# A two-layer decoder trunk with expert gathers: the first norm ahead of the S5 sines, V gathers ahead of U, and each round's ranking begun earlier

## The chip, the cores and the metric

The kernel runs on one core of one Trainium2 chip. The metric is the device time of one execution in microseconds (us), as the median of several runs. Five engines work in parallel, each through its own list of instructions in order: TensorE (PE; its weight loads are shown as PEld), VectorE (DVE), ScalarE (ACT), GpSimd (POOL) and SyncE (SP), which only issues transfers here. Sixteen DMA engines carry the transfers. The engines wait for each other by semaphores.

## The reference

The input is x, 512 tokens of width 1024, in float32. Layer 0 projects the normed input and feeds a gated linear recurrence (HGRN2, 4 heads) and a complex diagonal state space model (S5); layer 1 is a gated DeltaNet with 8 heads. After each mixer stands an expert layer (PEER), which makes most of the traffic:

```python
q = (xt @ w_q).reshape(n_tok, PEER_HEADS, 2, PEER_DHALF)
scores = jnp.einsum('thcd,ckd->thck', q, sub_keys)
top_s, top_i = lax.top_k(scores, PEER_TOPK)
cand_s = (top_s[:, :, 0, :, None] + top_s[:, :, 1, None, :]).reshape(n_tok, PEER_HEADS, n_cand)
sel_s, sel_pos = lax.top_k(cand_s, PEER_TOPK)
expert_id = jnp.take_along_axis(cand_e, sel_pos, axis=-1)
gate = jax.nn.softmax(sel_s, axis=-1)
...
act = gelu(jnp.einsum('td,tkd->tk', xb, u_tab[eb]))
return jnp.einsum('tk,tkd->td', gb * act, v_tab[eb])
```

Every token has 8 heads with 16 experts each, and every expert is one row of 1024 floats from a table U and one from a table V. A final norm ends the trunk. The S5 part needs, before its first state, the cosine and sine of its angles, their powers by doubling, and products of these with its B and C weights.

## The kernel before

**Rounds, steps and slots.** The expert layers are cut into 64 rounds (`ROUNDS`): 2 layers x 4 tiles of 128 tokens x 8 heads. A round has 16 steps (`TOPK`), one per chosen expert. A step gathers 128 rows of U, one for each token of the tile (512 KB), and 128 rows of V. VectorE multiplies the U rows with the tokens and sums (`dot`); when all 16 dots of a round are there, ScalarE takes the gelu, VectorE multiplies by the gate (`weights`), spreads the result (`spread`) and, after a matmul of TensorE (`spread_w`), writes diagonals (`diagonals`). TensorE then sums V rows with these diagonals, four experts at a time (`values`). So the V rows of round r are used during round r + 1, at slots 4, 8, 12 and at slot 0 of the one after.

Everything else is laid between these steps by hand. Each engine walks the same clock of slots (16 to a round; negative slots lie ahead of round 0), and the class `Paced` lets a part of the work go on when the slot that it names has come. A slot is no time: it only fixes the order in which one engine's instructions stand. The mixer of layer 0 for tokens 0 to 255 (g = 0) lies at slots -170 to 0, that for tokens 256 to 511 in the first rounds, and the mixer of layer 1 in rounds 17 to 29 and 33 to 45.

**The gathers.** GpSimd issues them in order (lines 555 to 561): at each step U of round r, then V of round r - 1. U has 6 buffers (`NU`), V 10 (`NV`). A U gather waits for the dot six before it (`u_free`), a V gather for the matmuls of the V rows ten before it (`v_free`). Step 0 of a round also waits for the ids, `ids_ready` for U and `vids_ready` for V.

**The ranking.** `route(g)` on VectorE finds the 16 best experts of one head of one tile in 18 pieces (two top-16 searches over 128 keys, one over 256 sums, then the ids, line 1814). In step k of round r one piece of `route(r + 1)` is done, two when k is even. Then `gates` stands at step 12 and `value_ids` at step 14; TensorE's `spread_ids`, a matmul that brings the ids into the order of V, stands at slot 13. The scores that `route` reads come from `query` (two chunks of weights) and `scores`, at the slot that `query_at` names and 4.5 slots later.

**The head of the kernel.** VectorE first builds masks (lines 1464 to 1482), among them a memset of `lanes0`, 2064 columns, and sums of the identity for `m8`, `bsel` and `place`. ScalarE then takes an exponent of the S5 steps, another of their products, one for the HGRN bounds, and two sines; then come `norm_squares(0)` and `norm_squares(1)`: the squares of tokens 0 to 255 and of 256 to 511, each followed by its root (Ln, then Exp with scale -0.5). TensorE sums the squares in between (`norm_sum`, line 572, twice, ahead of everything else). VectorE doubles the angles (`for m in range(8)`, lines 1528 to 1541), and only then scales the first tokens (`mixer_in(0)`, line 1488, into `hm`), after which TensorE's projections can begin (line 585). The products for B and C end with `ab_ready` (line 1592), for which TensorE's `pair_weights` (lines 695 and 699, slot -156) waits; the tables of powers follow.

Of the kernel before, what the change touches and what calls it, by code (L numbers as in the profile page):

```python
# [24 lines left out]
DC = D // P  # L25
# [21 lines left out]
ROUNDS = 2 * HEADS  # L47

# [32 lines left out]
def query_at(gi, q):  # L81

    return 16 * ((-2, 10, 30, 46)[gi] + q) + 5
# [136 lines left out]
def trunk(nc, xT, wall, glu_w, s5_b, s5_bt, s5_c, small, u_tab, v_tab, out):  # L220
    ctx = ExitStack()
    with ctx:
# [64 lines left out]
        halves = scr[:, :, :].rearrange("p a (b t) -> p (a b) t", b=2)  # L287
        turn_pair = cols[:, 480:512].rearrange("p (s w) -> p s w", w=2)
# [125 lines left out]
        def rcol(i, n, dt=F32):  # L414
# [29 lines left out]
            "const_pool", "masks_built", "sq_ready", "sum_ready", "root_ready", "hm_ready", "e_mm", "u_ready",  # L444
# [61 lines left out]
        def _(pool):  # L506
# [16 lines left out]
            pool.iota(col, [[1, P]], base=0, channel_multiplier=0).then_inc(s["const_pool"], 1)  # L523

# [25 lines left out]
            for r in range(ROUNDS + 1):  # L550
# [6 lines left out]
                for k in range(TOPK):  # L557
                    if r < ROUNDS:
                        gather_u(r, k)
                    if r:  # L560
                        gather_v(r - 1, k)
# [4 lines left out]
        def _(pe):  # L566
            def norm_sum(g):

                for k in range(DC):
                    if k % 4 == 0:  # L570
                        pe.wait_ge(s["sq_ready"], 2 * g + k // 4 + 1)
                    mm = pe.matmul(ps[2 + g][:, 0:GT], mean_d[:, :], halves[:, k, :], start=(k == 0), stop=(k == DC - 1))
                mm.then_inc(s["sum_ready"], 1)
# [3 lines left out]
            norm_sum(1)  # L577
# [178 lines left out]
            def head_in(g, hd):  # L756
# [3 lines left out]
                for j in range(4):  # L760
# [3 lines left out]
                    if j == 0 and g:  # L764
                        if hd:
                            pe.wait_ge(s["mixh_ready"], n)
                        else:
                            pe.wait_ge(s["u_ready"], 8)
                    if j >= 2:
# [263 lines left out]
            paced += [Paced(-156, pair_weights())]  # L1033
# [23 lines left out]
            for r in range(ROUNDS + 1):  # L1057
                done = r // PH - 1 if r % PH == 1 and r > PH else None
                for x in range(2 * TOPK):
# [3 lines left out]
                    if k == 2.5 and r:  # L1063
# [13 lines left out]
                    if k == 13 and r + 1 < ROUNDS:  # L1077
# [10 lines left out]
        def _(act):  # L1088
            own = Chain(act, s["act_own"])

            def norm_squares(g):

                act.wait_ge(x_loaded[g], 16)
                if g:
                    act.wait_ge(s["sum_ready"], g)
                for i in range(2):
                    act.activation(halves[:, 4 * i:4 * i + 4, :], h[:, 4 * i:4 * i + 4, own_tokens(g)],
                                   ACT.Square).then_inc(s["sq_ready"], 1)
                act.wait_ge(s["sum_ready"], g + 1)
                root = (trt, nrt)[g]  # L1100
                own.link(act.activation(root, ps[2 + g][:, 0:GT], ACT.Ln, bias=eps_col))
                act.activation(root, root, ACT.Exp, scale=-0.5).then_inc(s["root_ready"], 1)

            act.wait_ge(s["masks_built"], 1)
# [9 lines left out]
            norm_squares(0)  # L1114
            norm_squares(1)
# [271 lines left out]
            def out_rows(gi):  # L1387
# [9 lines left out]
                act.wait_ge(s["hm_ready"], 2)  # L1397
# [4 lines left out]
            paced += [Paced(-155.5, pair_weights())]  # L1402
# [50 lines left out]
        def _(dve):  # L1453
# [18 lines left out]
            dve.memset(lanes0, 0.0)  # L1472
            link(tt(mask32[:, :], sh.bitcast(F32), maskc[:, :], ALU.mult))
            dve.memset(place, 0.0)
            dve.tensor_reduce(m8, ident[:, :].rearrange("p (b i) -> p i b", i=8), AX.X, ALU.add)
            dve.tensor_reduce(bsel.rearrange("p (s j) -> p j s", s=4),
                              ident[:, :].rearrange("p (j s i) -> p j s i", j=4, s=4), AX.X, ALU.add)
            link(dve.tensor_reduce(rt[:, 0:8], ident[:, :].rearrange("p (i k) -> p i k", i=8), AX.X, ALU.add))
            for sub in range(4):
                m = dve.tensor_copy(place[:, sub, 8 * sub:8 * sub + 8], rt[:, 0:8])  # L1480
# [645 lines left out]
```

## Time and profile before

| | |
|---|---|
| median of 3 runs | 3164.28 us (3163.48 to 3164.44) |
| profiled execution, its own time | 3170.61 us |
| its span, first to last instruction | 3168.9 us |
| busy: PE, DVE, ACT, POOL | 2320.8, 2256.3, 743.0, 2177.4 us |
| mean granted TensorE clock | 0.855 of full speed |
| moved by DMA | 1189.17 MB, of it 1073.87 MB by the gathers |

Read it so: no engine is busy for more than three quarters of the span, while the gathers and the weights together keep the DMA engines loaded from the first gather to nearly the end. The page's line of GB/s by slice (a slice is 79.2 us) shows when the transfers run at their full rate. A view of waits says for whom an engine waited; a wait of an engine that is not the bound costs nothing by itself.

### The profile page before, as it was taken

Reading aid. Unit: us, or ns where it says so; the run is one execution under the profiler, and the core shown is the slowest. Engines: PE = TensorE matmul, PEld = TensorE weight load, DVE = VectorE, ACT = ScalarE, POOL = GpSimd, SP = SyncE. Lnnn points to the kernel's source line nnn. Section 1 sums busy time; section 2 is a strip of 40 time slices with the busy share of each in tenths; the row PEclk is TensorE's granted clock in tenths of the full one; section 3 lists DMA queues with packets and bytes.
Section 4 is the critical chain, followed back from the end, with each engine's and each line's share of the span. In section 5 each row is a group of like instructions: output and inputs, shape, how many; then the busy total and the mean of one; then the engine's idle time right before and its main releaser. Section 6 shows DMA issues by size and latency. Waiting matters only on the chain.

```text
span 3168.9 us, 33143 instructions
## 1 busy us (share of the span) xinstructions
PE 2320.8 (73%) x11320; PEld 1310.8 (41%) x11320; DVE 2256.3 (71%) x6178; ACT 743.0 (23%) x1272; POOL 2177.4 (69%) x2064
## 2 busy tenths in 40 slices
PE   7978798676656888887756889887756766555555
PEld 6767454332222655564412566664412322111111
DVE  7638878766667778777666777787676766777662
ACT  4412222120101443452101334443111110111000
POOL 0005777777777777777777767777777777777774
PEclk9889888887778899998977899998878877887778
DMA  4228999999999999999999999999999999999997
GB/s 158 67 66 325 409 388 409 387 409 409 409 409 402 408 400 405 401 403 354 407 409 409 409 400 390 409 409 393 389 409 409 409 410 409 408 407 406 404 404 291
DMA packets 330985, 1189.17 MB, mean 375 GB/s; under 512 B 36160, under 2 KB 42304, under 8 KB 330560
## 3 DMA queue, kind: packets, MB, share of 16 engines
q0 software_dynamic: 294912, 1073.87, 85.8%
q1 hardware_dynamic: 35904, 113.17, 9.5%
q8 instruction: 90, 1.47, 0.2%
q14 instruction: 79, 0.65, 0.1%
HBM read 1184.80 MB, written 2.10 MB: 375 GB/s over the span
## 4 chain that ended last, share of the span: by engine, by line
POOL 46%; issue 18%; PE 15%; DMA 15%; DVE 5%; ACT 1%; SPq 0%; POOLq 0%; ACTq 0%; DVEq 0%
POOL arena L545 24%; POOL arena L533 22%; DMA arena<-u_tab,cols 8%; PE ps L585 7%; DMA arena<-v_tab,cols 6%; PE ps L649 4%; DVE arena L1836 2%; PE ps L723 1%; DMA h<-xT 0%; PE ps L802 0%; PE ps L943 0%; DVE arena L1937 0%; PE ps L940 0%; PE ps L920 0%; DVE cols L1754 0%
## 5 line engine op out<-in xcount | busy, mean ns | idle before, releaser
L1836 DVE CUSTOM_DVE_ANT_0 arena<-arena 128x1024 f32<-128x1024 f32 x1024 | 1253.0, 1224 | 692.4 <-DMA arena<-u_tab,cols 687.8
L533 POOL DMA_INDIRECT arena<-u_tab,cols x1024 | 1056.6, 1032 | 642.8 <-DVE cols L1814 317.8
L545 POOL DMA_INDIRECT arena<-v_tab,cols x1024 | 1118.4, 1092 | 322.3 <-issue 292.7
L649 PE MATMUL ps<-arena,scr 128*32 128x512 f32 x4096 | 982.7, 752 | 444.3 <-DMA arena<-v_tab,cols 351.1
L585 PE MATMUL ps<-arena,wring 128*128 128x256 f32 x3200 | 778.2, 398 | 28.3 <-ACT arena L1312 15.7
L585 PEld LDWEIGHTS ps<-arena,wring 128*128 128x128 f32 x3200 | 622.1, 200 | 174.8 <-issue 57.5
L649 PEld LDWEIGHTS ps<-arena,scr 128*32 128x32 f32 x4096 | 166.4, 124 | 1046.5 <-DMA arena<-v_tab,cols 666.9
L635 PE MATMUL ps<-sel,scr 128*128 128x16 f32 x128 | 34.3, 347 | 237.2 <-DVE scr L1847 237.0
L1156 ACT ACTIVATE cols<-cols 128x16 f32<-128x16 f32 x64 | 13.8, 216 | 695.1 <-DVE cols L1836 694.9
L635 PEld LDWEIGHTS ps<-sel,scr 128*128 128x128 f32 x128 | 28.8, 277 | 284.6 <-DVE scr L1847 282.0
L1151 ACT ACTIVATE cols<-cols 128x16 f32<-128x16 f32 x64 | 19.7, 308 | 529.5 <-DVE cols L1780 529.3
L1836 DVE DVE_READ_ACCUMULATOR2_ANT cols<- 128x1 f32 x1024 | 84.5, 83 | 0.0
L920 PE MATMUL ps<-arena 128*128 128x128 f32 x448 | 65.5, 290 | 21.6 <-DVE arena L1950 19.2
L1156 ACT ACT_TABLE_LOAD x63 | 80.8, 1283 | 1.1
L920 PEld LDWEIGHTS ps<-arena 128*128 128x128 f32 x448 | 56.2, 195 | 50.7 <-DVE arena L1950 31.8
L1749 DVE MAX8 cols<-arena 128x8 f32<-128x128 f32 x256 | 61.5, 282 | 12.9 <-ACT arena L1138 12.7
L1754 DVE FIND_INDEX8 cols<-cols,arena 128x8 uint32<-128x128 f32 x256 | 69.8, 284 | 0.0
L1937 DVE SCALAR_TENSOR_TENSOR arena<-arena,consts 128x256 f32<-128x256 f32 x144 | 63.4, 481 | 2.6 <-ACT arena L1299 1.9
L1488 DVE SCALAR_TENSOR_TENSOR arena<-h,consts,rt 128x256 f32<-128x256 f32 (+1 forms) x96 | 36.8, 436 | 36.2 <-ACT rt L1180 31.1
L1357 ACT ACTIVATE arena<-ps 128x512 f32<-128x512 f32 x48 | 28.6, 597 | 142.0 <-PE ps L920 141.8
L1950 DVE COPY_PREDICATED arena<-arena,ps 128x512 f32<-128x512 uint32 x72 | 48.6, 723 | 12.5 <-PE ps L943 11.1
L943 PE MATMUL ps<-arena 128*128 128x128 f32 x384 | 51.2, 276 | 1.3 <-ACT arena L1357 1.1
(369 smaller groups left out, 2564.3 us busy)
## 6 DMA issues: line engine op xcount, KB each, us to landing
wring<-wall SPq DMA_DIRECT2D x200, 512.0 KB, 6.8
arena<-u_tab,cols POOLq DMA_INDIRECT x1024, 10.5
arena<-v_tab,cols POOLq DMA_INDIRECT x1024, 10.7
h<-xT SPq DMA_DIRECT2D x2, 1024.0 KB, 11.8
arena<-glu_w SPq DMA_DIRECT2D x2, 1024.0 KB, 12.4
out<-arena SPq DMA_DIRECT2D x4, 512.0 KB, 11.5
arena<-s_b SPq DMA_DIRECT2D x1, 512.0 KB, 9.3
arena<-s_bt SPq DMA_DIRECT2D x1, 512.0 KB, 10.0
```

The costliest lines, as they stand in the source:

```text
L533: pool.indirect_dma_start(out=uring[:, at % NU, :], out_offset=None, in_=u_tab, in_offset=bass.IndirectOffsetOnAxis(ap=ids[g % 2][:, k:k + ...
L545: pool.indirect_dma_start(out=vring[:, at % NV, :], out_offset=None, in_=v_tab, in_offset=bass.IndirectOffsetOnAxis(ap=vids[g % 3][:, k:k ...
L585: mm = pe.matmul(o, wring[:, n % NSLOT, k, :], rhs[k], start=(first and k == 0), stop=(k == DC - 1), skip_group_check=True)
L635: pe.matmul(ps[6][:, 0:TOPK], spw, bsel, start=True, stop=True).then_inc(s["w_mm"], 1)
L649: mm = pe.matmul(ps[4 + half][32 * j:32 * j + 32, :], wdiag[:, n, :], vring[:, at % NV, T * half:T * half + T], start=(g % PH == 0 and b = ...
L920: mm = pe.matmul(ps[2][:, tl(j)], negA[:, tl(j)], inv[:, tl(j)], start=(j == 0), stop=(j == 3), skip_group_check=True)
L943: mm = pe.matmul(ps[2][:, tl(j)], xs[:, tl(j)], invT[:, tl(j)], start=(j == 0), stop=(j == 3), skip_group_check=True)
L1156: act.activation(gelu[g % 2], dots[g % 2], ACT.Gelu).then_inc(s["gelu_ready"], 1)
L1749: m = dve.max(top_v[:, c, lo:lo + 8], keyed[:, c, :])
L1754: m = dve.max_index(top_i[:, c, lo:lo + 8], top_v[:, c, lo:lo + 8], keyed[:, c, :])
L1836: dve.tensor_tensor_reduce(uring[:, at % NU, :], uring[:, at % NU, :], xtok[:, g // PH % 2, :], 1.0, 0.0, ALU.mult, ALU.add, dots[g % 2][: ...
L1937: mm = stt(o, raw_in(i)[:, e, j:j + GT], conv_w[:, GH * i + 2 * p + e, j:j + 1], o, ALU.mult, ALU.add)
```

## The change

It has three parts.

**Head.** ScalarE takes the squares of tokens 0 to 255 before the second and third exponent and the sines; their root follows behind the sines. VectorE's sums of the identity move behind the angles, `lanes0` is cleared by GpSimd, and `mixer_in(0)` is done after the third of the eight rungs of the doubling, with a signal after each half. TensorE starts a projection when half of `hm` is there. The second norm becomes a paced part of its own: squares at slot -156.5 on ScalarE into a buffer of their own (`halves1`), the sum at -154 on TensorE into another bank (`ps[5]`), the root at -153.5.

**Gathers.** In a step, V of round r - 1 is issued ahead of U of round r. The first ten V gathers of round 0 are issued in steps 6 to 15 of round 0 instead of steps 0 to 9 of round 1.

**Ranking.** `route(r + 2)` is begun in step 11 of round r (`ROUTE_SLOT`) and goes on in round r + 1; whatever is left of `route(r + 1)` would be finished there. `gates` moves from step 12 to 10, `spread_ids` from slot 13 to 10.5 (not in round 0), `spread` from step 2 to 1, `spread_w` from 2.5 to 2, and most queries from slot 5 to slot 2 of their round.

```diff
+ROUTE_SLOT = 11
 def query_at(gi, q):
-    return 16 * ((-2, 10, 30, 46)[gi] + q) + 5
+    r = (-2, 10, 30, 46)[gi] + q
+    return 16 * r + (5 if r % 8 == 1 and r > 8 else 2)
...
+            pool.memset(lanes0, 0.0).then_inc(s["lanes_zero"], 1)
...
                 for k in range(TOPK):
+                    if r > 1 or (r and k >= NV):
+                        gather_v(r - 1, k)
+                    if r == 0 and k >= TOPK - NV:
+                        gather_v(0, k - (TOPK - NV))
                     if r < ROUNDS:
                         gather_u(r, k)
-                    if r:
-                        gather_v(r - 1, k)
...
             norm_sum(0)
-            norm_sum(1)
+
+            def second_norm():
+
+                norm_sum(1)
+                yield 0
...
                     if i == 0:
-                        pe.wait_ge(s["hm_ready"], g + 1)
+                        pe.wait_ge(s["hm_ready"], 2 * g + 1)
...
                     yield proj_at(g, ("u", i)) - proj_at(g, ("u", 0)) + 1.5
+                    if i == 0:
+                        pe.wait_ge(s["hm_ready"], 2 * g + 2)
...
                 pe.wait_ge(s["ab_ready"], 1)
-                pe.wait_ge(s["root_ready"], 2)
...
-            paced += [Paced(-156, pair_weights())]
+            paced += [Paced(-156, pair_weights()), Paced(-154, second_norm())]
...
-                    if k == 2.5 and r:
+                    if k == 2 and r:
                         spread_w(r - 1)
...
-                    if k == 13 and r + 1 < ROUNDS:
+                    if k == (13 if r == 0 else 10.5) and r + 1 < ROUNDS:
                         spread_ids(r + 1)
...
+            def second_norm():
+
+                squares(1)
+                yield 3
+                norm_root(1)
...
             act.activation(cols[:, 16:32], small_in("s5_ldt"), ACT.Exp).then_inc(s["s5_trig_exp"], 1)
+            act.wait_ge(s["const_pool"], 1)
+            act.wait_ge(s["masks_built"], 1)
+            squares(0)
             act.wait_ge(s["s5_theta"], 1)
...
             act.activation(cols[:, 432:448], cols[:, 432:448], ACT.Sin).then_inc(s["s5_trig"], 1)
-            norm_squares(0)
-            norm_squares(1)
+            norm_root(0)
...
-            dve.memset(lanes0, 0.0)
...
+                if m == 2:
+                    mixer_in(0)
...
+            nxt = route(1)
             for r in range(ROUNDS + 1):
-                nxt = route(r + 1) if r + 1 < ROUNDS else iter(())
...
-                    if r and k == 2:
+                    if r and k == 1:
                         spread(r - 1)
...
+                    if k == ROUTE_SLOT:
+                        for _ in nxt:
+                            pass
+                        nxt = route(r + 2) if r + 2 < ROUNDS else iter(())
                     next(nxt, None)
                     if k % 2 == 0:
                         next(nxt, None)
-                    if r + 1 < ROUNDS and k == 12:
+                    if r + 1 < ROUNDS and k == 10:
                         gates(r + 1)
```

## Rows read from the trace of the kernel before

**Rows 1.** Page, part 2: GB/s that the DMA engines moved, by slice.
```profile
GB/s 158 67 66 325 409 388 409 387 409 409 409 409 402 408 400 405 401 403 354 407 409 409 409 400 390 409 409 393 389 409 409 409 410 409 408 407 406 404 404 291
```

**Rows 2.** Waits of GpSimd: us in total, times, longest us.
```profile
POOL arena L533 <- DVE cols L1814: 317.8, 32, 244.3
...
POOL arena L545 <- PE ps L649: 29.5, 64, 4.0
```

**Rows 3.** Windows: us, busy of PE, PEld, DVE, ACT, POOL, clock, DMA share, GB/s.
```profile
24.00:28.00 4.00, 4.00 (x10) 3.15 (x11) 3.73 (x21) 1.93 (x2) 0.00 (x0) 0.50 0.01 4
...
247.00:327.00 80.00, 68.34 (x328) 50.90 (x327) 64.59 (x198) 19.25 (x33) 52.74 (x49) 0.91 0.96 366
407.00:447.00 40.00, 34.38 (x190) 22.06 (x194) 35.29 (x106) 13.08 (x17) 26.72 (x24) 0.79 0.96 368
...
1947.00:1987.00 40.00, 34.90 (x218) 26.29 (x219) 31.08 (x81) 15.44 (x34) 31.77 (x28) 0.91 0.99 373
1407.00:1507.00 100.00, 71.14 (x425) 41.68 (x426) 74.01 (x192) 32.13 (x62) 79.27 (x69) 0.88 0.97 361
```

**Rows 4.** Line 465, the first half of x (issued at 1.26): issue to landing.
```profile
DMA to landing us min/median/max: 8.5/8.5/8.5
```

**Rows 5.** Timeline of the head: start, us, engine, line, operation, idle before.
```profile
4.39 1.78 DVE L1472 MEMSET arena<- 128x2064 f32 x1 [0.38 <-issue]
...
8.40 0.22 ACT L1108 ACTIVATE cols<-cols 128x16 f32<-128x16 f32 x1 [0.46 <-DVE cols L1505]
...
10.26 1.99 ACT L1097 ACTIVATE scr<-h 128x1024 f32<-128x1024 f32 x2
...
10.58 0.17 DVE L1523 SCALAR_TENSOR_TENSOR cols<-cols 128x16 f32<-128x16 f32 x1
...
11.44 5.85 PE L572 MATMUL ps<-scr,mean_d 128*128 128x256 f32 x16 [11.44 <-ACT scr L1097]
...
17.32 0.47 ACT L1101 ACTIVATE rt<-ps,cols 128x256 f32<-128x256 f32 x1 [3.78 <-PE ps L572]
...
17.82 1.28 ACT L1102 ACT_TABLE_LOAD   x1
...
19.11 0.42 ACT L1102 ACTIVATE rt<-rt 128x256 f32<-128x256 f32 x1
...
22.25 3.26 DVE L1488 SCALAR_TENSOR_TENSOR arena<-h,consts,rt 128x256 f32<-128x256 f32 x8
...
23.75 6.53 PE L572 MATMUL ps<-scr,mean_d 128*128 128x256 f32 x16 [6.46 <-ACT scr L1097]
...
39.38 0.69 DVE L1592 TENSOR_TENSOR arena<-arena 128x512 f32<-128x512 f32 x1
...
47.38 1.04 PE L695 MATMUL ps<-ident,arena 128*128 128x128 f32 x8
...
69.96 0.43 DVE L1692 SCALAR_TENSOR_TENSOR arena<-arena 128x256 f32<-128x256 f32 x1 [10.16 <-ACT arena L1235]
```

**Rows 6.** Timeline of GpSimd: the first U gather of round 37.
```profile
1944.22 1.87 POOL L533 DMA_INDIRECT arena<-u_tab,cols  x1 [4.19 <-DVE cols L1814]
```

**Rows 7.** Timeline of the last rounds.
```profile
3117.19 0.94 POOL L533 DMA_INDIRECT arena<-u_tab,cols  x1 [0.30 <-issue]
3118.44 1.00 POOL L545 DMA_INDIRECT arena<-v_tab,cols  x1 [0.30 <-issue]
...
3128.95 3.49 PE L649 MATMUL ps<-arena,scr 128*32 128x512 f32 x10 [1.51 <-DMA arena<-v_tab,cols]
3129.38 0.29 DVE L1847 TENSOR_TENSOR scr<-cols,sel 128x128 f32<-128x128 f32 x1
...
3132.37 0.40 PE L635 MATMUL ps<-sel,scr 128*128 128x16 f32 x2
```

**Rows 8.** Round 34: the copy of the scores, and the dot of step 11.
```profile
1836.48 0.60 ACT L1138 ACTIVATE arena<-ps 128x512 f32<-128x512 f32 x1 [5.80 <-PE ps L610]
...
1837.99 1.23 DVE L1836 CUSTOM_DVE_ANT_0 arena<-arena 128x1024 f32<-128x1024 f32 x1 [1.74 <-DMA arena<-u_tab,cols]
```

More of the change, by code:

```diff
@@ L287, in trunk @@
         halves = scr[:, :, :].rearrange("p a (b t) -> p (a b) t", b=2)
+        halves1 = region(7296, DC, GT)
         turn_pair = cols[:, 480:512].rearrange("p (s w) -> p s w", w=2)
@@ L571, in norm_sum @@
                         pe.wait_ge(s["sq_ready"], 2 * g + k // 4 + 1)
-                    mm = pe.matmul(ps[2 + g][:, 0:GT], mean_d[:, :], halves[:, k, :], start=(k == 0), stop=(k == DC - 1))
+                    mm = pe.matmul(ps[(2, 5)[g]][:, 0:GT], mean_d[:, :], (halves, halves1)[g][:, k, :], start=(k == 0),
+                                   stop=(k == DC - 1))
                 mm.then_inc(s["sum_ready"], 1)
@@ L768, in head_in @@
                             pe.wait_ge(s["u_ready"], 8)
+                    if n == 1 and j == 1:
+                        pe.wait_ge(s["root_ready"], 2)
                     if j >= 2:
@@ L1089, in _, with squares, norm_root @@
             own = Chain(act, s["act_own"])
-            def norm_squares(g):
+            def squares(g):
                 act.wait_ge(x_loaded[g], 16)
-                if g:
-                    act.wait_ge(s["sum_ready"], g)
                 for i in range(2):
-                    act.activation(halves[:, 4 * i:4 * i + 4, :], h[:, 4 * i:4 * i + 4, own_tokens(g)],
+                    act.activation((halves, halves1)[g][:, 4 * i:4 * i + 4, :], h[:, 4 * i:4 * i + 4, own_tokens(g)],
                                    ACT.Square).then_inc(s["sq_ready"], 1)
+            def norm_root(g):
                 act.wait_ge(s["sum_ready"], g + 1)
                 root = (trt, nrt)[g]
-                own.link(act.activation(root, ps[2 + g][:, 0:GT], ACT.Ln, bias=eps_col))
+                own.link(act.activation(root, ps[(2, 5)[g]][:, 0:GT], ACT.Ln, bias=eps_col))
                 act.activation(root, root, ACT.Exp, scale=-0.5).then_inc(s["root_ready"], 1)
-            act.wait_ge(s["masks_built"], 1)
+            def second_norm():
+                squares(1)
+                yield 3
+                norm_root(1)
             act.wait_ge(s["small_loaded"], 16)
             act.activation(cols[:, 16:32], small_in("s5_ldt"), ACT.Exp).then_inc(s["s5_trig_exp"], 1)
+            act.wait_ge(s["const_pool"], 1)
+            act.wait_ge(s["masks_built"], 1)
+            squares(0)
             act.wait_ge(s["s5_theta"], 1)
@@ L1471, in _ @@
             dve.tensor_copy(bmask, sh.bitcast(F32))
-            dve.memset(lanes0, 0.0)
             link(tt(mask32[:, :], sh.bitcast(F32), maskc[:, :], ALU.mult))
[L1474 to L1480, printed above, removed]
-            link(m)
             dve.memset(m32.rearrange("p (c l) -> p c l", l=HC)[:, :, 0:1], 0.0).then_inc(s["masks_built"], 1)
@@ L1514, in _ @@
             dve.tensor_copy(sn, t1).then_inc(s["s5_theta"], 1)
+            fold = region(22528, 8)
+            dve.memset(place, 0.0)
+            dve.tensor_reduce(m8, ident[:, :].rearrange("p (b i) -> p i b", i=8), AX.X, ALU.add)
+            dve.tensor_reduce(bsel.rearrange("p (s j) -> p j s", s=4),
+                              ident[:, :].rearrange("p (j s i) -> p j s i", j=4, s=4), AX.X, ALU.add)
+            link(dve.tensor_reduce(fold, ident[:, :].rearrange("p (i k) -> p i k", i=8), AX.X, ALU.add))
+            for sub in range(4):
+                m = dve.tensor_copy(place[:, sub, 8 * sub:8 * sub + 8], fold)
             dve.wait_ge(s["lb_e"], 1)
@@ L1525, in _, with mixer_in @@
             link(ts(c1, t0, 1.0, None, ALU.add))
+            def mixer_in(g):
+                dve.wait_ge(s["root_ready"], g + 1)
+                if g:
+                    dve.wait_ge(s["e_mm"], 20)
+                for i in range(2):
+                    norm_apply(0, (trt, nrt)[g], h[:, :, own_tokens(g)], hm,
+                               range(4 * i, 4 * i + 4)).then_inc(s["hm_ready"], 1)
             for m in range(8):
@@ L1635, in states @@
                         dve.wait_ge(s["s5_pr"], n)
+                    else:
+                        dve.wait_ge(s["lanes_zero"], 1)
                     bu = heads2(drive_bank(g, st))
```

12 lines of the change are left out of this document (3 added, 9 removed).

## The prediction

> **What bounds the kernel now.** I read the page first. Its line of bandwidth by slice [rows 1] has two stages: three slices at 158, 67 and 66 GB/s, then about 409 in most slices from the fourth on. The second stage is the gathers: 2048 of them, 512 KB each. One takes 524,288 B / 409 GB/s = 1.28 us of the DMA engines, 2048 take 2625 us, and the weights streamed beside them take the rest. So from the first gather on, the DMA engines are the bound. Time can be won at four places only: the first gather comes earlier, the engines idle less at the start of the stream, they idle less inside it, or the tail is shorter.
>
> Second, GpSimd's waits [rows 2]. The first gather waits 244.3 us, for the first ids. Beside that GpSimd waited 317.8 - 244.3 = 73.5 us in 31 pieces for a round's ids, and 29.5 us for free V buffers. A wait of GpSimd costs only what the DMA engines idle once the gathers already queued have run out.
>
> Third, the windows, for what they idled [rows 3]. In the first 80 us of the stream the rate is 366, so (409 - 366)/409 x 80 = 8.4 us are lost. Windows of 20 us over the rest, read one after the other, show eight stretches below 409 that begin within 45 us of an ids wait; the first and the last stand in the rows (368 over 40 us: 4.0 us, 373 over 40 us: 3.5 us), and the eight add up to 18.5 us. Three more stretches have no ids wait ahead: 1407 to 1507 (361: 11.7 us) and two near 2200 (7.1 us). There GpSimd works without pause at slow gathers. In the other rounds an ids wait of 2 to 4 us leaves no trace in the rate.
>
> **The head.** Before, everything hangs on one order. ScalarE takes exponents, then sines, then the squares of tokens 0 to 255 at 10.26, which had landed at 1.26 + 8.5 = 9.8 [rows 4, 5]. TensorE sums them, waits until 23.75 for the second half of x, sums that for 6.5 us, and starts its projections near 30.1. Then five chunks of 3.5 us bring it to the transposes at 47.38 (line 695), which found their input ready at 39.38 + 0.69 = 40.1 [rows 5].
>
> After, step by step. The squares start at 9.8 and take 2.0, ending at 11.8. Both remaining exponents, the table load and the sines come behind them; the same pieces took from 8.40 to the first use of the sines at 10.58, 2.2 us. So VectorE goes on at 11.8 + 2.2 = 14.0 instead of 10.6: 3.4 later. That the memset of 1.78 left VectorE and the mask sums moved into its wait gains nothing, since both end before 9.8. Its chain of doublings (11.67 us for seven, 1.6 each, 0.5 ahead) reaches the third rung at 17.7. The root: TensorE starts at 10.9, 5.9 us, so Ln at 16.8 and the Exp ends 2.2 later, at 19.1 (before: 17.32 to 19.53). VectorE waits 1.5, scales tokens 0 to 255 for 3.3, and does five doublings: 30.5 against 25.5, 5.0 later. TensorE may begin its projections when half of them is scaled, near 20.9, nine us earlier. Five chunks later, by about 41 (up to 3 us for the slow clock included), it stands before line 695, whose input now comes at 40.1 + 5.0 = 45.1. It starts there 2.2 us earlier than before. But the second norm sum, once in front, now lies behind it: 16 matmuls, 3.5 us at full clock (half of the 6.5 at half clock). Net +1.3 us, and the wait of 4 us may drop the clock: after the pause ahead of 23.75 the granted clock was 0.50 [rows 3]. That costs up to 2.7 us more. Bounds: -2 (the second sum falls into a gap) and +6. I take +2. VectorE's lateness hides otherwise: it idles 10.16 us before 69.96 [rows 5]. What follows up to the first gather is mostly TensorE's own work, so the shift carries through.
>
> The row also shows a table load of 1.28 us between Ln and Exp, at 17.82. The Trainium skill (ScalarE: Activation LUTs, "Table sets: the hidden batching unit") says that one set holds both functions, so that Ln and then Exp need one load. By it the root would come 1.3 us earlier and my head would be +0.7; the trace does not agree, there are two loads.
>
> **Start of the stream.** V gathers 0 to 9 of round 0 are issued from step 6 of round 0, in place of round 1. They fill idle DMA time: at most 8.4 us less the first fill of about 2, so 6. But VectorE was busy 64.6 and TensorE 68.3 of these 80 us [rows 3], and ten V transfers (12.8 us) now stand among round 0's U transfers and weights, which makes the last dots of round 0 later and leaves round 1 to VectorE. I take -3, bounds 0 and -6.
>
> **Inside the stream.** The ranking has 18 pieces, two on even steps and one on odd. Begun at step 0 it ended at step 11, just when dot 10 frees the U buffer that the next round's first gather takes; hence waits such as the 4.19 us [rows 6]. Begun at step 11 of the round before, it ends at step 6: five steps, some 13 us, of slack. The 73.5 us go. The work itself is unchanged. Of the 18.5 us of idle transfers behind them I count 10: in the first stretch GpSimd also waited for late dots, and slow gathers will still thin out the queue. Bounds 3 and 18.5. The three stretches without an ids wait stay. The earlier gates, the ids spread at step 10.5 and the w spread one step earlier are costed at nothing: all lie in slots where VectorE and TensorE idle for DMA; uncovered, they are moved and not added.
>
> The Trainium skill (DMA: Bandwidth & Descriptors, "Where 436 GB/s comes from") says that about 358 GB/s of HBM per core binds a transfer from HBM to SBUF. By it no stretch here would be below the limit and this term would be 0. The trace does not agree: it holds 409 over whole slices [rows 1].
>
> **The tail.** The last U gather goes out at 3117.19 and the last V gather of round 62 behind it, at 3118.44. TensorE is busy with that V until 3132.4, so the weights spread by VectorE at 3129.4 wait for it [rows 7]. With V first, TensorE is done 1.2 earlier and VectorE ready about 1.3 later, still ahead. So -1, bounds -1.3 and +1.3.
>
> **Sum.** +2 - 3 - 10 - 1 = -12 us against the profiled execution's span of 3168.9 (own time 3170.61). The median of the runs, 3164.28, is 6.3 us below that own time; the difference is taken over unchanged: 3152.
>
> **Rivals.**
> A, likeliest (0.48): as above, -8 to -20, so 3144 to 3156.
> B (0.22): the ids waits were hidden anyway. For it: most of them show at 409 GB/s. Against: the eight stretches. Then 3 of 18.5 come back: +2 - 3 - 3 - 1 = -5, 3159.
> C (0.12): the head does what its new order suggests, because TensorE's nine us carry past line 695. It needs VectorE 5 us faster than my chain. -7 in place of +2: -21, 3143.
> D (0.08): round 0 is flooded. V's 12.8 us push U and weights back and round 1, bound by VectorE, returns nothing: +5 in place of -3, -4 in all, 3160.
> E, slower (0.10): V now stands ahead of U in GpSimd's order, so a V gather without a free buffer holds back U. V 10 needs matmuls that follow the diagonals of step 3; once the ids no longer hold GpSimd it arrives there a step early. At 3 us in each of 62 rounds this is 186 us of waits in place of 73.5, and at 18.5 lost per 73.5 it costs 47, less the 18.5: +28, with the rest +26, 3190. It decides from 73.5/62 = 1.2 us a round. Against: V waits sum to 29.5 now [rows 2], the wait moves by one gather only (1.25 us), and U would have waited for its own dot shortly after.
> A late score is no rival: the slowest kind of round has its scores copied at 1836.48, step 11 begins at 1837.99 [rows 8], and the query now starts three steps earlier.
>
> **Chances and range.** What a measurement of this kernel can tell from no change is about 0.2%, 6.3 us: 3158 and 3170.6. A gives 0.45 faster and 0.03 same; C 0.12 faster; B 0.07 and 0.15; D 0.02 and 0.05 with 0.01 slower; E 0.10 slower. Rounded: faster 0.65, same 0.24, slower 0.11. The range takes A, B, D and the near half of C with all bounds: 3142 to 3165.
>
> **What would show it.** Right: the first gather near 249; line 695 near 45, waiting for VectorE; no ids wait in GpSimd's list but the first; windows at 409 in the eight stretches; 1407 to 1507 still low; the last gather 10 to 13 us earlier. Wrong: a first gather below 244 (C), V waits above 100 us (E), or unchanged idle in the eight stretches (B).

## The result: slower by 0.33%

The changed kernel takes 3173.30 us, the median of 17 runs (3167.34 to 3189.96), beside 3165.45 us for the kernel before (17 runs, 3156.11 to 3169.28). The ratio is 1.0033, with a 95% interval of 1.0022 to 1.0044; the two medians alone lie 0.25% apart, the means 0.33%. I had forecast 3152 us and faster. The profiled execution of after took 3173.89 us, with a span of 3172.2 us and a mean granted clock of 0.843.

Single executions of one and the same kernel differ here by 13 us before and 23 us after, and a profile is one execution. So the sizes below come from ratios of many runs, and the profiles tell where.

The waits of GpSimd come first (us in total, times, longest us), as in [rows 2].

```profile
POOL arena L537 <- DVE cols L1840: 246.9, 2, 246.0
POOL arena L549 <- PE ps L660: 109.7, 107, 11.2
POOL arena L537 <- DVE cols L1862: 15.8, 13, 2.3
```

The waits for a round's ids are gone: 0.9 us is left beside the first, where 73.5 us were. The waits of V gathers for free buffers went from 29.5 to 109.7 us. The ranking did what it was meant to, and another wait took the place of the one removed. What that wait cost is a matter for the experiments.

Next the start of each stage. First gathers of a round in GpSimd's timeline of after (start, us, engine, line, operation, idle before and releaser): rounds 0 and 1, and then rounds 2 and 63, where a V gather now stands ahead of the first U gather.

```profile
250.57 1.09 POOL L537 DMA_INDIRECT arena<-u_tab,cols  x1 [245.99 <-DVE cols L1840]
...
288.14 0.94 POOL L537 DMA_INDIRECT arena<-u_tab,cols  x1 [0.88 <-DVE cols L1840]
...
337.50 1.03 POOL L549 DMA_INDIRECT arena<-v_tab,cols  x1 [0.30 <-issue]
338.83 1.17 POOL L537 DMA_INDIRECT arena<-u_tab,cols  x1 [0.30 <-issue]
...
3084.52 1.01 POOL L549 DMA_INDIRECT arena<-v_tab,cols  x1 [0.31 <-issue]
3085.84 0.93 POOL L537 DMA_INDIRECT arena<-u_tab,cols  x1 [0.30 <-issue]
```

And the same starts of rounds 0, 1, 2 and 63 of before:

```profile
247.17 1.09 POOL L533 DMA_INDIRECT arena<-u_tab,cols  x1 [244.34 <-DVE cols L1814]
...
278.66 1.87 POOL L533 DMA_INDIRECT arena<-u_tab,cols  x1 [3.37 <-DVE cols L1814]
...
326.40 0.94 POOL L533 DMA_INDIRECT arena<-u_tab,cols  x1 [1.44 <-DVE cols L1814]
...
3078.79 0.94 POOL L533 DMA_INDIRECT arena<-u_tab,cols  x1 [0.30 <-issue]
```

Counted from the first gather of a round, U or V, these two executions say: the head costs 3.4 us, rounds 0 and 1 cost 7.7 (86.9 us in place of 79.2), rounds 2 to 62 give back 5.4 (2747.0 in place of 2752.4), and from round 63's first gather to the end of the last one 2.3 more come back (62.2 in place of 64.5). That adds up to 3.4 us, beside 3.3 between the spans. The windows of after (columns as in [rows 3]) show the same places:

```profile
247.00:327.00 80.00, 62.14 (x302) 51.07 (x304) 62.73 (x196) 16.75 (x30) 44.30 (x41) 0.87 0.86 324
407.00:447.00 40.00, 29.12 (x168) 17.15 (x166) 34.03 (x101) 12.37 (x17) 31.46 (x29) 0.82 1.03 408
1407.00:1507.00 100.00, 72.37 (x473) 48.72 (x474) 79.57 (x208) 31.77 (x64) 78.57 (x71) 0.88 1.00 390
1947.00:1987.00 40.00, 33.25 (x203) 24.41 (x196) 29.84 (x81) 15.44 (x34) 29.26 (x25) 0.91 1.00 388
```

The first 80 us fell from 366 to 324 GB/s; 3.6 us of this window lie ahead of the first gather of after, and counted from each kernel's own first gather the rate is 367 before and 333 after. The stretch at 407 recovered from 368 to 408, as forecast; that at 1947 only from 373 to 388; and that at 1407, where I had expected no change, rose from 361 to 390.

### The profile page after: what moved, and what is told of

It reads as the page before. It is cut to its first block, busy times and chain, and to the rows that moved or that the text cites. A ratio compares the mean times of both kernels' runs of the same rounds, so it can differ in the third digit from the quotient of the medians.

```text
span 3172.2 us, 33144 instructions
## 1 busy us (share of the span) xinstructions
PE 2313.0 (73%) x11320; PEld 1337.6 (42%) x11320; DVE 2261.1 (71%) x6177; ACT 741.1 (23%) x1272; POOL 2186.4 (69%) x2065
## 4 chain that ended last, share of the span: by engine, by line
POOL 31%; PE 26%; DMA 21%; issue 13%; DVE 7%; ACT 2%; POOLq 0%; SPq 0%; ACTq 0%; DVEq 0%
POOL arena L549 16%; POOL arena L537 15%; DMA arena<-u_tab,cols 14%; PE ps L596 13%; DMA arena<-v_tab,cols 7%; PE ps L660 6%; DVE arena L1862 2%; PE ps L735 1%; PE ps L934 1%; PE ps L957 1%; PE ps L673 0%; DVE arena L1963 0%; PE ps L646 0%; PE ps L954 0%; PE ps L675 0%
## 5 line engine op out<-in xcount | busy, mean ns | idle before, releaser
L537 POOL DMA_INDIRECT arena<-u_tab,cols x1024 | 1083.4, 1058 | 570.3 <-issue 307.3
L549 POOL DMA_INDIRECT arena<-v_tab,cols x1024 | 1098.9, 1073 | 389.1 <-issue 279.5
L660 PE MATMUL ps<-arena,scr 128*32 128x512 f32 x4096 | 929.2, 725 | 414.0 <-DMA arena<-v_tab,cols 327.1
L596 PE MATMUL ps<-arena,wring 128*128 128x256 f32 x3200 | 825.0, 415 | 39.5 <-ACT arena L1334 15.8
L596 PEld LDWEIGHTS ps<-arena,wring 128*128 128x128 f32 x3200 | 654.4, 210 | 174.4 <-issue 32.2
L1178 ACT ACTIVATE cols<-cols 128x16 f32<-128x16 f32 x64 | 13.8, 216 | 941.0 <-DVE cols L1862 940.9
L1153 ACT ACTIVATE arena<-ps 128x512 f32<-128x512 f32 x32 | 19.1, 597 | 321.0 <-PE ps L596 320.9
L1178 ACT ACT_TABLE_LOAD x63 | 80.8, 1283 | 1.1
L1379 ACT ACTIVATE arena<-ps 128x512 f32<-128x512 f32 x48 | 28.6, 596 | 139.8 <-PE ps L934 139.8
```

What stands on the lines that cost most here:

```text
L537: pool.indirect_dma_start(out=uring[:, at % NU, :], out_offset=None, in_=u_tab, in_offset=bass.IndirectOffsetOnAxis(ap=ids[g % 2][:, k:k + ...
L549: pool.indirect_dma_start(out=vring[:, at % NV, :], out_offset=None, in_=v_tab, in_offset=bass.IndirectOffsetOnAxis(ap=vids[g % 3][:, k:k ...
L596: mm = pe.matmul(o, wring[:, n % NSLOT, k, :], rhs[k], start=(first and k == 0), stop=(k == DC - 1), skip_group_check=True)
L660: mm = pe.matmul(ps[4 + half][32 * j:32 * j + 32, :], wdiag[:, n, :], vring[:, at % NV, T * half:T * half + T], start=(g % PH == 0 and b = ...
L1178: act.activation(gelu[g % 2], dots[g % 2], ACT.Gelu).then_inc(s["gelu_ready"], 1)
```

## The experiments

Twelve kernels, each timed in five rounds beside the kernel before. The first four do one part each, the next four leave one out or join two, and the last four look for the cause and for a better version.

### One part alone

**Head alone.** The head's part of the diff, nothing of gathers or ranking.

```diff
+            squares(0)
             act.wait_ge(s["s5_theta"], 1)
...
+                if m == 2:
+                    mixer_in(0)
```

> The kernel before with the head part of the change alone (squares first, lanes0 on GpSimd, mixer_in(0) after the third rung, second norm paced). Theory T1: the changed kernel's first gather came at 250.57 against 247.17, and this is the head's own doing, so +3.4 us here too, first gather 250 to 251, rounds as in the kernel before. Rival T2 (the head shift is made up for in the first rounds): first gather late but the whole time within 1 us.

Measured: 3170.61 us, ratio 1.0020 (1.0006 to 1.0034). The head costs 0.2%, about 6 us, more than the 3.4 expected.

**Ranking alone.** `ROUTE_SLOT` and all slots that go with it; gathers and head as before.

```diff
+                    if k == ROUTE_SLOT:
+                        for _ in nxt:
+                            pass
+                        nxt = route(r + 2) if r + 2 < ROUNDS else iter(())
```

> The kernel before with the ranking part alone (ranking begun in step 11 two rounds back, gates, spreads, queries moved). T1: in the profiles of the changed kernel rounds 2 to 62 took 5.4 us less than before, and this is the ranking's doing: -4 to -8 us, GpSimd's ids waits gone. T2 (the ids waits were hidden): within 2 us.

Measured: 3154.77 us, ratio 0.9959 (0.9946 to 0.9972), about 13 us faster, more than the 4 to 8 expected.

**Order alone.** V of round r - 1 ahead of U of round r in each step, nothing else.

```diff
+                    if r:
+                        gather_v(r - 1, k)
                     if r < ROUNDS:
                         gather_u(r, k)
-                    if r:
-                        gather_v(r - 1, k)
```

> The kernel before with V of the round before issued ahead of U in every step, and no V gather in round 0. T1: the order itself is harmless inside the stream and shortens the tail: -1 to -4 us. T3 (a V gather without a free buffer holds U back): +5 to +10 us, with V waits of GpSimd well above the 29.5 us of before.

Measured: 3166.58 us, ratio 0.9999 (0.9987 to 1.0011). Alone, the order is worth nothing that can be told, up to 4 us either way. GpSimd's waits for V buffers did rise, from 29.5 to 62.2 us, and those for ids fell from 73.5 to 40.5: waits for V buffers are not a cost by their sum.

**Early V alone.** The ten V gathers in steps 6 to 15 of round 0, with U ahead of V.

```diff
+                    if r == 0 and k >= TOPK - NV:
+                        gather_v(0, k - (TOPK - NV))
+                    if r > 1 or (r and k >= NV):
                         gather_v(r - 1, k)
```

> The kernel before with the first ten V gathers issued in steps 6 to 15 of round 0, and U still ahead of V. T1: this is what costs: round 0's dots come later, TensorE stands at spread_ids(1) for the ids of round 1 some 7 us longer than the 4.7 of before, and round 2 begins about 9 us late: +6 to +10 us. T3 (the order V ahead of U is what costs): within 2 us.

Measured: 3172.86 us, ratio 1.0024 (1.0013 to 1.0036). What I had put at -3 us costs 7.6.

### Two together, or one left out

**Ranking and order.** The ranking's part with V ahead of U; before's head, no early V.

```diff
+ROUTE_SLOT = 11
...
+                    if r:
+                        gather_v(r - 1, k)
                     if r < ROUNDS:
                         gather_u(r, k)
```

> The kernel before with the ranking part and V ahead of U, no V gather in round 0, old head. Alone, the ranking gave 0.9959 and the order 0.9999. T1 (the parts add up): 0.9958, about -13 us. T4 (they clash: without ids waits GpSimd reaches V gathers whose buffers TensorE has not yet freed, and with V in front these hold U back): rounds 2 to 8 take 284 to 287 us instead of 279.1, V waits near 100 us, ratio 0.998 to 1.000.

Measured: 3160.89 us, ratio 0.9984 (0.9973 to 0.9996). Beside the 0.9959 of ranking alone, V ahead of U takes back 0.25%, 8 us of the 13; by the two intervals it is 0.08 to 0.42%.

**The change without the early V gathers.**

```diff
-                    if r > 1 or (r and k >= NV):
+                    if r:
                         gather_v(r - 1, k)
-                    if r == 0 and k >= TOPK - NV:
-                        gather_v(0, k - (TOPK - NV))
```

> The changed kernel without its ten V gathers in round 0 (V of round 0 again in round 1, V ahead of U in each step). T1: the early gathers cost 0.24% alone, so 1.0009 here against 1.0033. T4: the same difference or more, since the V wait of 11.2 us in round 1 goes too; round 1 under 47 us instead of 50.7.

Measured: 3169.66 us, ratio 1.0013 (1.0002 to 1.0024), 0.20% below the change. Round 1 did not come under 47 us, as I had expected: it took 49.5.

**The change with U ahead of V.**

```diff
-                    if r > 1 or (r and k >= NV):
-                        gather_v(r - 1, k)
...
                     if r < ROUNDS:
                         gather_u(r, k)
+                    if r > 1 or (r and k >= NV):
+                        gather_v(r - 1, k)
```

> The changed kernel with U ahead of V in each step, early V gathers and all else kept. T1 (the order is harmless): 1.0033 as the change. T4: the ranking's gain comes back, rounds 2 to 8 near 280 us, V waits near 60 us, ratio 1.000 (0.9959 x 1.0020 x 1.0024 = 1.0003).

Measured: 3166.28 us, ratio 0.9999 (0.9988 to 1.0010), 0.34% below the change. Of all parts, the order takes most from it.

**The change with before's head.**

```diff
-                if m == 2:
-                    mixer_in(0)
+            mixer_in(0)
```

> The changed kernel with the head of the kernel before. T1: the head costs 0.20% alone, so 1.0013; first gather back at 244 to 247. T2 (the head's delay is absorbed by round 1): no better than 1.0033.

Measured: 3169.26 us, ratio 1.0013 (1.0000 to 1.0026), 0.20% below the change, as the head alone had it.

The single effects multiply to 1.0020 x 0.9959 x 1.0024 x (0.9984 / 0.9959) = 1.0028; measured is 1.0033 with an interval of 0.0011 to either side. The product is less certain than that, since each of its factors has such an interval, so this says that no large effect is missing, and not that each part is known to a microsecond.

### Looking for the cause, and for a better version

**Head reordered.** The head's part, but with exponents and sines ahead of the squares, as before, and `mixer_in(0)` after the sixth rung of the doubling.

```diff
             act.activation(cols[:, 432:448], cols[:, 432:448], ACT.Sin).then_inc(s["s5_trig"], 1)
+            squares(0)
             norm_root(0)
...
-                if m == 2:
+                if m == 5:
                     mixer_in(0)
```

> The head part alone, but with exponents and sines ahead of the first squares as in the kernel before, and mixer_in(0) after the sixth rung instead of the third. If it is the squares ahead of the sines that delay VectorE, and so ab_ready, the transposes of pair_weights run at 41 instead of 45.4 (before 47.4), and with the second norm sum behind them (3.5 us) the first gather comes 2 to 3 us earlier than before: ratio 0.999. Rival (the paced second norm itself costs): first gather still near 250, ratio 1.002.

Measured: 3162.65 us, ratio 0.9998 (0.9985 to 1.0010); the 0.2% is gone, though the 0.1% of gain that I had expected is not seen. The first U gather goes out at 243.53 in its profile.

**Ranking and the reordered head.**

```diff
+ROUTE_SLOT = 11
...
+                if m == 5:
                     mixer_in(0)
```

> The ranking part together with that reordered head, gathers as before. If the parts add: 0.9959 x 0.999 = 0.995. Rival: no better than the ranking alone, 0.996, or above 0.997 if the head costs.

Measured: 3151.65 us, ratio 0.9955 (0.9939 to 0.9971). This is the fastest kernel of the study and beats before and after, but it cannot be told from ranking alone (0.9959).

**Ranking, with V two steps later.** If V gathers that wait for buffers are the trouble, let V come when its buffers are surely free.

```diff
+                    at = TOPK * (r - 1) + k - 2
+                    if at >= 0:
+                        gather_v(at // TOPK, at % TOPK)
```

> The ranking part alone with V issued two steps later than before: in step k U of this round, then V number k - 2. T4 (a V gather in front without a free buffer holds back U, and the earlier V stands the more it does): V waits under 40 us against 61.3 of the ranking alone, stream at least as fast, but the tail 2.5 us longer, since TensorE waits for the last V: ratio 0.995 to 0.9965. Rival (V late costs by itself, TensorE gets V too late for its slots): 0.998 or more.

Measured: 3182.13 us, ratio 1.0050 (1.0031 to 1.0069): 0.9% worse than ranking alone. My expectation failed, and its rival held. GpSimd's waits for V buffers did fall, to 32.5 us, but now TensorE waits for V rows. The waits of TensorE in this kernel (us in total, times, longest):

```profile
PE ps L654 <- DMA arena<-v_tab,cols: 544.4, 440, 6.6
```

and in ranking alone:

```profile
PE ps L651 <- DMA arena<-v_tab,cols: 400.3, 323, 3.6
```

Its rounds 2 to 62 took 2781 us in the profile, 46 more than those of ranking alone (this execution lies 15 us above the median of its kernel), nearly all of them in rounds 17 to 29 and 33 to 45, where the mixer of layer 1 stands between the sums on TensorE. That late V rows push this mixer back is my reading of the two waits; no run isolates it.

**Ranking and four early V gathers.** Only the last four steps of round 0 carry one.

```diff
+                    if r == 0 and k >= TOPK - 4:
+                        gather_v(0, k - (TOPK - 4))
+                    if r > 1 or (r and k >= 4):
                         gather_v(r - 1, k)
```

> The ranking part with four V gathers of round 0 in its steps 12 to 15, V of round 1 from step 4 on, U ahead of V. If early V costs by pushing back U transfers in round 0 (6 us for ten), four of them behind most of the U gathers cost 0 to 2 us: 0.996 to 0.9965. Rival (the early V fills idle DMA time after all once it is small): 0.995. If it is any early V at all: 0.998.

Measured: 3153.53 us, ratio 0.9959 (0.9943 to 0.9975). No loss and no gain beside ranking alone: four V transfers, none of them ahead of the row for the dot of step 11, harm nothing that the interval of 0.16% can tell.

### All profiles side by side

Each kernel has one profile. From the first U gathers of rounds 0, 2 and 63 in each, in us. Where V stands ahead of U, a V gather lies in front of the U gathers of rounds 2 and 63: with early ranking this puts some 1.3 us into the first column that belong to the next round, in order alone 2.4, and it changes rounds 2 to 62 by 0.1, in order alone by 1.1.

| kernel | rounds 0 and 1 | rounds 2 to 62 | ranked early | V ahead of U | ten early V |
|---|---|---|---|---|---|
| before | 79.2 | 2752.4 | | | |
| head alone | 77.8 | 2746.7 | | | |
| head reordered | 79.6 | 2744.2 | | | |
| order alone | 77.6 | 2753.9 | | yes | |
| early V alone | 84.7 | 2745.8 | | | yes |
| ranking alone | 80.8 | 2734.9 | yes | | |
| ranking, reordered head | 78.2 | 2736.4 | yes | | |
| ranking, four early V | 78.5 | 2742.7 | yes | | (four) |
| change with U ahead of V | 85.0 | 2738.6 | yes | | yes |
| ranking and order | 83.7 | 2745.3 | yes | yes | |
| change without early V | 81.3 | 2749.8 | yes | yes | |
| change, before's head | 91.2 | 2750.1 | yes | yes | yes |
| after | 88.3 | 2747.0 | yes | yes | yes |
| ranking, V two steps later | 79.7 | 2781.3 | yes | (later) | |

Without the last row, rounds 2 to 62 fall into three groups: 2748.6 us on average in the five without early ranking, 2738.1 in the four with it and U ahead of V, and 2748.1 in the four with it and V ahead of U. The gain of 10.5 us and its loss stand side by side, and every value of the second group lies below every value of the others, though the nearest two are only 1.5 us apart. Rounds 0 and 1 take 77.6 to 83.7 us where the ten V gathers stand in round 1, and 84.7 to 91.2 where they stand in round 0.

The same timelines say where the gain and the loss lie. Rounds 2 to 7 take 287.0, 281.7 and 285.0 us on average in the three groups, rounds 24 to 31 358.7, 355.9 and 359.8, rounds 40 to 47 360.9, 355.1 and 359.2. So a third of the loss, 3.3 us, comes early, and most of the rest in those two later stretches, 3.9 and 4.1. The middle one is uncertain, since the five kernels without early ranking spread there from 354.0 to 362.9.

## Why the prediction was wrong

**Where it failed.** Two terms: "Start of the stream", -3 with the bounds 0 and -6, and the weighing of V ahead of U, which I put at nothing in the likeliest case. The term inside the stream was right for the ranking alone, the head's was right in sign and too small, and the tail gained more than its bound.

**Start of the stream: -3 forecast, +7.6 measured, outside its bounds.** I had argued that V transfers fill idle DMA time. They do so first. The two windows of 40 us behind the first gather, of before:

```profile
247.20:287.20 40.00, 33.10 (x157) 27.94 (x156) 34.35 (x102) 6.77 (x13) 22.27 (x22) 0.96 0.93 346
287.20:327.20 40.00, 35.24 (x171) 23.01 (x172) 30.36 (x96) 12.48 (x21) 30.64 (x28) 0.86 1.00 388
```

and of after:

```profile
250.60:290.60 40.00, 28.18 (x138) 24.08 (x138) 28.44 (x90) 5.50 (x11) 31.19 (x28) 0.89 0.99 382
290.60:330.60 40.00, 33.96 (x175) 25.90 (x174) 32.22 (x98) 11.99 (x20) 15.76 (x17) 0.85 0.79 284
```

In the first 40 us the rate rises from 346 to 382, which is worth (382 - 346)/409 x 40 = 3.5 us. In the next 40 it falls from 388 to 284, which costs 10.2 us. Net 6.7, most of the 7.7 of the stage. The transfers idle one round later, but the delay arises in round 0, as the order of each engine makes plain. Six V transfers of 1.28 us, 7.7 us, now stand ahead of the row that the dot of step 11 needs, and in round 0 the ids of round 1 are finished behind that dot. VectorE spent 34.35 us of the first window working before and 28.44 after. Its waits for U rows in that window, before and then after:

```profile
DVE arena L1836 <- DMA arena<-u_tab,cols: 5.4, 1, 5.4
```

```profile
DVE arena L1862 <- DMA arena<-u_tab,cols: 11.2, 7, 5.5
```

The first row of all is waited for in both, 5.4 and 5.5 us; the other 5.7 are new. So the ids came at 287.70, 37.1 us after the first gather, where they had taken about 31; and TensorE, whose `spread_ids(1)` stands in its list ahead of the mixer for tokens 256 to 511, stood still for them. TensorE's timeline of after (start, us, matmul, idle before and releaser):

```profile
288.12 0.61 PE L640 MATMUL ps<-sel,scr 128*128 128x16 f32 x2 [11.28 <-DVE scr L1841]
...
301.88 0.80 PE L748 MATMUL ps<-arena 128*128 128x128 f32 x2 [6.04 <-DVE arena L1692]
...
309.86 8.88 PE L596 MATMUL ps<-arena,wring 128*128 128x256 f32 x40
318.67 1.92 PE L660 MATMUL ps<-arena,scr 128*32 128x512 f32 x16
```

Early V alone has the same wait, and before had less than half of it:

```profile
282.30 0.61 PE L631 MATMUL ps<-sel,scr 128*128 128x16 f32 x2 [10.45 <-DVE scr L1817]
```

```profile
278.63 0.61 PE L629 MATMUL ps<-sel,scr 128*128 128x16 f32 x2 [4.66 <-DVE scr L1815]
```

I had written the step down, "makes the last dots of round 0 later and leaves round 1 to VectorE", and took only 3 us off for it. It was rival D's mechanism, and D's +5 was near. Taking ten V transfers out of round 1 gave back little: from one first U gather to the next it took 47.7 us before and 46.6 in early V alone, 49.5 in the change without early V and 50.7 in the change. GpSimd's wait for VectorE's dots in round 1 of early V alone shows what held it there, as D had it:

```profile
POOL arena L533 <- DVE cols L1838: 18.9, 12, 3.0
```

Its waits for TensorE in the same stretch are 2.0 us. What D did not have is TensorE, whose mixer work is pushed from round 0 into round 1 by the wait for the ids; in the change itself this ends in the wait of 11.18 us shown below. How the two engines share the length of round 1 is not separated by any run.

**V ahead of U: nothing forecast, +8 measured.** After the ids no longer held it, GpSimd reached V number 10 of a round before TensorE had the buffer free; this gather has 74 of the 109.7 us of waits. GpSimd's timeline of after shows the worst case, with the U gather that stood behind it:

```profile
320.84 0.94 POOL L549 DMA_INDIRECT arena<-v_tab,cols  x1 [11.18 <-PE ps L660]
322.08 1.03 POOL L537 DMA_INDIRECT arena<-u_tab,cols  x1 [0.30 <-issue]
```

The release is the `values` of 318.67 above. In 316 to 320 the transfers moved 42 GB/s:

```profile
316.00:320.00 4.00, 4.00 (x29) 2.49 (x27) 3.96 (x12) 0.60 (x1) 0.00 (x0) 1.00 0.10 42
```

The Trainium skill (Perfetto Trace Analysis, "Tensor Engine Instruction (MATMUL, LD_WEIGHTS)") says that GpSimd takes its instructions strictly in order; the row agrees, the U gather goes out only 0.30 us behind the V gather that had waited 11.18.

This is rival E, whose sign, V waits above 100 us, came true, and whose size was wrong. E took 186 us of waits at 18.5 lost per 73.5, 28 us for the lost rate. Measured were 109.7 us of waits and a loss of 8 us. How it came about shows in the waits, here of ranking alone and then of ranking with V ahead of U:

```profile
POOL arena L547 <- PE ps L651: 61.3, 87, 3.9
POOL arena L535 <- DVE cols L1838: 43.7, 39, 2.4
```

```profile
POOL arena L547 <- PE ps L651: 105.9, 102, 7.5
POOL arena L535 <- DVE cols L1838: 21.8, 20, 2.4
```

The kernel before had, for a free U buffer:

```profile
POOL arena L533 <- DVE cols L1836: 29.5, 23, 2.9
```

Early ranking alone takes the V waits from 29.5 to 61.3 us and those for a U buffer from 29.5 to 43.7, and GpSimd, now ahead, waits there without harm to the rate. V ahead of U then turns U waits into V waits, and the longest grows from 3.9 to 7.5. My argument against E, that "the wait moves by one gather only (1.25 us), and U would have waited for its own dot shortly after", holds for half: the order adds 44.6 us of V waits and takes away 21.9 of U waits. And it missed what a wait hits. A held U gather makes a dot late, and behind the dots of a round stand the weights, the diagonals and the sums that free the next V buffers; a V gather that is held with its U already out makes no dot of its step late. The rate over rounds 2 to 7 shows it. In this order: before, ranking alone, and ranking with V ahead of U, one window each.

```profile
330.00:620.00 290.00, 232.90 (x1236) 145.71 (x1236) 236.38 (x696) 73.82 (x111) 221.78 (x196) 0.83 1.01 397
```

```profile
330.00:620.00 290.00, 232.16 (x1244) 142.22 (x1245) 241.61 (x716) 73.80 (x112) 229.00 (x201) 0.87 1.02 405
```

```profile
330.00:620.00 290.00, 229.31 (x1233) 147.25 (x1234) 237.29 (x704) 73.56 (x111) 224.69 (x197) 0.83 1.01 397
```

397, 405 and again 397 GB/s: of 8.5 us lost to idle transfers, ranking leaves 2.8, and the order brings all of them back. These three profiles show it most strongly; over all profiles the order takes back 3.3 of 5.3 us in these rounds. That it is the dots, and not the V rows themselves, is argued from these rows and from V two steps later, where late V rows have a price of their own; the two were not separated further.

**Inside the stream: -10 forecast.** Ranking alone gives 13 us by its ratio (9 to 17 by its interval), and the groups of profiles 10.5. The ids waits went, and the stretches behind them rose. The one at 1947, which the change brought only to 388 GB/s, is whole in ranking alone, where round 37 starts 19 us earlier, at 1925.55:

```profile
1928.00:1968.00 40.00, 34.58 (x218) 24.45 (x217) 31.43 (x83) 16.07 (x35) 31.97 (x27) 0.96 1.03 409
```

Rival B, that these waits were hidden anyway, falls with its -3.

**Head: +2 forecast, about +6 measured.** The order of events was as worked out, with my figures in brackets: VectorE goes on at 13.79 (14.0), the root ends at 19.4 (19.1), TensorE starts its projections at 21.28 (20.9) and line 707, which was 695, at 45.42 (45.1).

```profile
13.79 0.18 DVE L1544 SCALAR_TENSOR_TENSOR cols<-cols 128x16 f32<-128x16 f32 x1 [0.66 <-ACT cols L1136]
...
18.96 0.42 ACT L1117 ACTIVATE rt<-rt 128x256 f32<-128x256 f32 x1
...
21.28 19.88 PE L596 MATMUL ps<-arena,wring 128*128 128x256 f32 x80 [4.15 <-DVE arena L1501]
45.42 1.09 PE L707 MATMUL ps<-ident,arena 128*128 128x128 f32 x8 [4.26 <-DVE arena L1616]
46.35 3.43 PE L711 MATMUL ps<-arena 128*128 128x128 f32 x16
49.58 2.09 PE L596 MATMUL ps<-arena,wring 128*128 128x256 f32 x8
51.50 3.62 PE L578 MATMUL ps<-arena,mean_d 128*128 128x256 f32 x16
```

The same place of before:

```profile
48.25 1.95 PE L699 MATMUL ps<-arena 128*128 128x128 f32 x16
50.04 17.43 PE L585 MATMUL ps<-arena,wring 128*128 128x256 f32 x80
```

What I left at "may" happened: after the wait of 4.26 us the granted clock in 46 to 49 was 0.59, and the 16 matmuls of line 711 took 3.43 us where those of line 699 had taken 1.95 at a clock of 1.00. So the projections go on at 49.58, only 0.5 earlier than the 50.04 of before, and the norm sum then takes 3.5 us out of them: 3.0 later in all, close to the 3.4 between the two first gathers. At full clock it would have been 1.5, the +1.3 of my working. (That working took half of 6.5 as 3.5; it is 3.3. The sum measured 3.62.) The first gather of eight profiles with before's head lies between 242.1 and 247.2, 245.0 on average, and that of four with the new head between 250.1 and 251.3, 250.6 on average: 5.6 us, inside my bounds and nearer to the upper. The averages have 2.6 us beyond the 3.0 for three reasons. The profile of before, on which I had worked, was a late one, since its second half of x was there late (its squares start at 22.64, those of the other seven at 21.16 to 22.45): its transposes start at 47.38, those of the eight at 46.06 on average, so that the new head, at 45.19 on average, is only 0.9 us earlier there and not 2.0; that is 1.1. In two of the four profiles, head alone and the change with U ahead of V, the eight transposes too ran slowly, 1.97 us in place of 1.04; that is 0.5. The rest, about 1.0, comes behind 70 us and stays open. The reordered head shows that this wait was the matter. TensorE finds its input ready, and the sixteen matmuls take 1.95 us again:

```profile
21.12 19.22 PE L592 MATMUL ps<-arena,wring 128*128 128x256 f32 x80 [4.08 <-DVE arena L1497]
40.46 1.09 PE L703 MATMUL ps<-ident,arena 128*128 128x128 f32 x8
41.39 1.95 PE L707 MATMUL ps<-arena 128*128 128x128 f32 x16
```

Its first gather lies at 242.6 on average of two profiles. That is rival C's way, which wanted VectorE 5 us faster; the change itself did not have it.

**Tail: -1 forecast, -2.3 in the profile, outside its bound of -1.3.** The w spread does not wait for TensorE any more, 0.3 us from VectorE's end to its start in place of 2.7:

```profile
3133.84 0.29 DVE L1873 TENSOR_TENSOR scr<-cols,sel 128x128 f32<-128x128 f32 x1
3134.40 0.61 PE L646 MATMUL ps<-sel,scr 128*128 128x16 f32 x2
...
3139.56 0.94 POOL L549 DMA_INDIRECT arena<-v_tab,cols  x1 [1.69 <-PE ps L660]
```

The last row is the only wait for a buffer among the last round's V gathers, at V number 10. Before it was at V number 6, and longer:

```profile
3131.16 0.94 POOL L545 DMA_INDIRECT arena<-v_tab,cols  x1 [4.03 <-PE ps L649]
```

4.03 less 1.69 is the 2.3 us; my sum had no such wait. The four profiles with early ranking and V ahead of U take 61.3 to 62.2 us from round 63's first gather to the end of the last one, the four with U ahead 63.9 to 65.8. Here V ahead of U is the better order. The term is too small to be tested by the time of a run.

**The sum.** By ratios: head +6, early V +8, ranking -13, V ahead of U under early ranking +8 with its gain in the tail included: +9 us, where I had -12. I gave 0.18 in all to D and E, the two mechanisms that decided, each as the only one to go wrong; both happened, and nothing in my range stood for that. D's size was near (+5 for +7.6), E's was not (28 for 8).

## What to carry to other kernels

When a wait at the head of a queue is removed, ask what the queue runs into next, and keep the gathers that start the longest chain ahead of those that can wait: in one queue, a gather without a free buffer holds back all behind it. A transfer moved into idle time of the DMA engines is free only if nothing that is late in that stage needs a transfer behind it; here 7.7 us of V rows delayed one round's ids by 6 us, and the next round, held by VectorE's dots and TensorE's sums, gave back little. Time the parts of a bundle one by one: the ranking alone was worth -0.4%, and the bundle turned it into +0.3%.

## What I had not expected of the hardware

The place of the V gathers in GpSimd's queue is narrow: with the ranking early, ahead of U in their step they cost 0.25%, two steps later 0.9%. One wait of TensorE of 4.26 us was followed by a granted clock of 0.59 over the next 3 us, so that sixteen small matmuls took 1.5 us longer than without it (3.43 in place of 1.95). Slow gathers are not a fixed trait of a stretch: 1407 to 1507 moved 361 GB/s in one profile and 390 in the other, though no part of the change was aimed at it, and rounds 24 to 31, in which it lies, took from 354.0 to 362.9 us in the five kernels without early ranking, so a loss read from one profile without a wait that explains it should not be carried into a sum as constant.
